# Transposing Q, K and the attention output by DMA instead of on TensorE in a hybrid attention and convolution block

## The edit

The K, Q and output transposes leave TensorE. SyncE issues a DMA that transposes instead: for K two per pair of tiles (128x256 each, into KT), for Q one per block (128x512, into QT), for the output one per block (128x512, into MIX). The PSUM copies go; the gate product reads and writes MIX in place, and comes later in VectorE's order, after the eviction of the block's first convolution projection. The input's transposes stay on TensorE.

```diff
+            def k_transpose(p):
+                sp.wait_ge(v_qb, p + 1)
+                for h in range(2):
+                    sp.dma_start_transpose(
+                        out=KT[:, h, p * 256:(p + 1) * 256].rearrange("p (t c) -> p t c", t=2),
+                        in_=QB[:, 2 * h:2 * h + 2, :].rearrange("p t d -> p (t d)")).then_inc(d_kt, 16)
+
+            def q_transpose(k):
+                sp.wait_ge(v_qb, NPAIR + k + 1)
+                if k == 0:
+                    sp.wait_ge(v_const, 1)
+                if k >= 2:
+                    sp.wait_ge(s_qk, NST * (k - 1))
+                sp.dma_start_transpose(out=QT[k % 2].rearrange("p (t c) -> p t c", t=4),
+                                       in_=QB[:, :, :].rearrange("p t d -> p (t d)")).then_inc(d_qt, 16)
+
+            def o_transpose(k):
+                h, qb = divmod(k, NQB)
+                sp.wait_ge(v_og, k + 1)
+                sp.dma_start_transpose(
+                    out=MIX[:, h, qb * 512:(qb + 1) * 512].rearrange("p (t c) -> p t c", t=4),
+                    in_=OGQ[:, 0, :]).then_inc(d_ot, 16)
...
-                if f >= 10 and f % 2 == 0:
-                    load_tabk((f - 6) // 2)
-            load_tabk(NPAIR - 2)
-            load_tabk(NPAIR - 1)
+                if f >= 8 and f % 2 == 0:
+                    k_transpose((f - 8) // 2)
+                    load_tabk((f - 8) // 2 + 2)
+            for p in range(NPAIR - 3, NPAIR):
+                k_transpose(p)
+                if p + 2 < NPAIR:
+                    load_tabk(p + 2)
             load_tabq(0)
-            for k in range(1, NBLK):
-                load_tabq(k)
-            sp.wait_ge(s_ga, NBLK)
-            load_xo(1)
+            q_transpose(0)
+            load_tabq(1)
+            for k in range(NBLK):
+                if k > 0:
+                    o_transpose(k - 1)
+                if k + 1 < NBLK:
+                    q_transpose(k + 1)
+                if k + 2 < NBLK:
+                    load_tabq(k + 2)
+                if k == NBLK - 2:
+                    sp.wait_ge(s_ga, NBLK)
+                    load_xo(1)
...
                 if s == 0:
-                    pe.wait_ge(v_qt, k + 1)
+                    pe.wait_ge(d_qt, 16 * (k + 1))
...
                     if half == 0:
                         wait_conv_read(pe, n0 - 2)
...
-                    if half == 4 and k > 0:
-                        wait_conv_read(pe, n0 - 1)
-                        o_transposes(k - 1, other)
                     q_project(k + 1, bank, half)
                 elif seg == 1:
                     if half == 0:
-                        if k > 0:
-                            pe.wait_ge(v_ma, k)
-                        else:
-                            wait_conv_read(pe, n0 - 1)
+                        wait_conv_read(pe, n0 - 1)
...
-            q_transposes(0, 4)
-
-            pe.wait_ge(v_gate, 1)
+
+            pe.wait_ge(d_kt, 32 * NPAIR)
             scores(0)
...
-            def ot_copy(k, bank):
+            def gate_product(k):
                 h, qb = divmod(k, NQB)
-                dve.wait_ge(s_ot, k + 1)
+                mix = MIX[:, h, qb * 512:(qb + 1) * 512]
+                dve.wait_ge(d_ot, 16 * (k + 1))
                 dve.wait_ge(v_gate, k + 1)
-                dve.tensor_tensor(out=MIX[:, h, qb * 512:(qb + 1) * 512], in0=PS[:, bank, :].bitcast(BF16)[:, 0:512],
-                                  in1=GATE[k % 2], op=ALU.mult).then_inc(v_ma, 1)
+                dve.tensor_tensor(out=mix, in0=mix, in1=GATE[k % 2], op=ALU.mult).then_inc(v_ma, 1)
...
                     normalise(k - 1)
                     conv_evict(n0 - 1)
-                    ot_copy(k - 1, seg_bank(k, 0 if k == NBLK - 1 else 1))
                 if k + 1 < NBLK:
                     qk_ms(NPAIR + k + 1)
                     q_post(k + 1, seg_bank(k, 0))
                     conv_evict(n0)
+                    if k > 0:
+                        gate_product(k - 1)
                     gate(k + 1, seg_bank(k, 2))
-                    qt_copy(k + 1, seg_bank(k, 2))
```

More of the change, by code:

```diff
@@ L240, in build_program @@
         d_y = [sem("d_y%d" % i) for i in range(3)]
+        d_kt = sem("d_k_tr")
+        d_qt = sem("d_q_tr")
+        d_ot = sem("d_o_tr")
         s_tr = sem("pe_front_tr")
         s_kv = sem("pe_kv")
-        s_kt = sem("pe_k_tr")
         s_conv = [sem("pe_cc"), sem("pe_cx"), sem("pe_cb"), sem("pe_gc")]
@@ L249, in build_program @@
         s_ga = sem("pe_ga")
-        s_qt = sem("pe_q_tr")
         s_qk = sem("pe_qk")
         s_pv = sem("pe_pv")
-        s_ot = sem("pe_o_tr")
         s_op = sem("pe_out")
@@ L259, in build_program @@
         a_v = sem("act_v")
-        a_kt = sem("act_kt")
         a_cc = sem("act_cc")
@@ L274, in build_program @@
         v_qb = sem("dve_qk_rope")
-        v_qt = sem("dve_qt")
         v_gate = sem("dve_gate")
@@ L362, in _ @@
             sp.dma_start(out=GFIN, in_=gfin_d).then_inc(d_gfin, 16)
-            sp.wait_ge(v_og, NBLK)
+            o_transpose(NBLK - 1)
             sp.wait_ge(v_ma, NBLK)
@@ L412, in kv_project @@
                 ins.then_inc(s_kv, 1)
[L414 to L433, removed]
             def token_major(w, k, bank, half):
@@ L504, in fill @@
                 n0 = SLOT0[k]
-                bank, other = seg_bank(k, seg), seg_bank(k, seg + 1)
+                bank = seg_bank(k, seg)
                 if seg == 0:
@@ L528, in fill @@
                         wait_conv_read(pe, n0)
-                    if half == 4:
-                        pe.wait_ge(v_gate, k + 2)
-                        q_transposes(k + 1, other)
                     conv_project(n0 + 1, range(2 * half, 2 * half + 2))
@@ L534, in fill @@
                     if half == 0:
-                        pe.wait_ge(v_qt, k + 2)
+                        pe.wait_ge(v_gate, k + 2)
                     if half == 4 and k in HALO_IN:
                         wait_conv_read(pe, n0 + 1)
-                        conv_halo(HALO_IN[k], other, 0)
+                        conv_halo(HALO_IN[k], seg_bank(k, seg + 1), 0)
                     conv_project(n0 + 2, range(2 * half, 2 * half + 2))
@@ L552, in _ @@
                         pe.wait_ge(v_halo, S1_HALO[f - 1] + 1)
-                    if f >= 6 and f % 2 == 0:
-                        pe.wait_ge(a_kt, (f - 6) // 2 + 1)
                     front_transposes(f + 1)
@@ L557, in _ @@
                     kv_project(f)
-                if f >= 5 and f % 2 == 1:
-                    pe.wait_ge(v_ht, min(f + 2, NFR))
-                    k_transposes((f - 5) // 2, 5)
                 for n in s1_slots(f):
@@ L570, in _ @@
                 q_project(0, 4, half)
-            pe.wait_ge(a_kt, NPAIR - 2)
-            k_transposes(NPAIR - 2, 5)
             wait_conv_read(pe, N1 - 4)
@@ L578, in _ @@
                 gate_project(0, 1, half)
-            pe.wait_ge(a_kt, NPAIR - 1)
-            k_transposes(NPAIR - 1, 5)
             wait_conv_read(pe, N1 - 3)
             conv_project(N1 - 1, range(KC))
-            pe.wait_ge(v_qn, NPAIR + 1)
-            q_transposes(0, 4)
-            pe.wait_ge(v_gate, 1)
+            pe.wait_ge(d_kt, 32 * NPAIR)
             scores(0)
@@ L597, in _ @@
                         fill(k, *divmod(hq, 8))
-                    if k == NBLK - 1 and s == 2:
-                        wait_conv_read(pe, NCONV - 2)
-                        o_transposes(k - 1, seg_bank(k, 0))
                     values(e)
@@ L608, in _ @@
                     pe.wait_ge(v_og, NBLK)
-                    pe.wait_ge(v_ma, NBLK)
                 else:
@@ L621, in _ @@
                         ins.then_inc(s_op, 1)
-                    if t == 0 and db == 1:
-                        pe.wait_ge(v_ma, NBLK - 1)
-                        o_transposes(NBLK - 1, 7)
                 ins.then_inc(s_op, 1)
@@ L670, in v_copy @@
                 act.copy(out=V1[:, :, 2 * p:2 * p + 2, 0:128], in_=src).then_inc(a_v, 1)
[L672 to L675, removed]
             def conv_evict(n):
@@ L721, in _ @@
                     front_square(f + 3)
-                if f >= 5 and f % 2 == 1:
-                    kt_copy((f - 5) // 2, 5)
             v_copy(NPAIR - 1)
@@ L727, in _ @@
             q_squares(0, 4)
-            kt_copy(NPAIR - 2, 5)
             conv_evict(N1 - 2)
             gate_tanh(0, 1)
-            kt_copy(NPAIR - 1, 5)
             conv_evict(N1 - 1)
@@ L839, in k_post @@
                 if p > 0:
-                    dve.wait_ge(s_kt, p)
+                    dve.wait_ge(d_kt, 32 * p)
                 X = QN[:, :].rearrange("p (h t s f) -> p h t s f", h=2, t=2, s=2)
@@ L854, in q_post @@
                 if k == 0:
-                    dve.wait_ge(s_kt, NPAIR)
+                    dve.wait_ge(d_kt, 32 * NPAIR)
                 else:
-                    dve.wait_ge(s_qt, k)
+                    dve.wait_ge(d_qt, 16 * k)
                 X = QN[:, :].rearrange("p (t s f) -> p t s f", t=4, s=2)
@@ L863, in q_post @@
```

(9 more changed lines are left out.)

## What the kernel has to compute

```python
hn = rmsnorm(h, norm_in)
proj = einsum('bsd,de->bse', hn, w_in)              # 2048 -> 6656
q, k, v, g_attn, cb, cc, cx, g_conv = split(proj)   # 1024, 256, 256, 1024, 4 x 1024
q = axial_rope(rmsnorm(q)) * 128 ** -0.5            # 8 heads of 128
k = axial_rope(rmsnorm(k))                          # 2 heads of 128, shared by 4 query heads each
attn = softmax(q @ k.T) @ v * silu(g_attn)          # bidirectional, over 4096 positions
u = cc * cx
conv = cb * (conv_b + sum(conv_w[j] * shift(u, j - 1) for j in range(3))) * silu(g_conv)
h = h + concat(attn, conv) @ w_out                  # 2048 -> 2048
return rmsnorm(h, norm_final)
```

## Baseline

| | |
|---|---|
| time, median of 3 runs | 1595.38 us (1594.69 to 1595.99) |
| profiled execution: its time | 1595.14 us |
| its span on the slowest core | 1593.6 us (cores 1590.3 to 1593.6) |
| granted TensorE clock, mean of a core | 0.995 to 0.998 |
| TensorE busy | 1523.3 us (96%) |
| ScalarE busy | 816.1 us (51%) |
| VectorE busy | 590.3 us (37%) |
| GpSimd busy | 114.9 us (7%) |
| first stage | about 0 to 305 us |
| blocks of attention | about 306 to 1372 us |
| table loads of Q on SyncE's queue | 256 KB, 2.7 us from issue to landing (median of 32) |

### One profiled run, no edit

The page is one execution under the profiler, slowest core; times in us unless marked ns, Lnnn a source line. Parts: engine busy times, 40 slices in busy tenths (PEclk is TensorE's granted clock), DMA queues, the critical chain, the costliest instruction groups (busy, mean ns, idle before and its releaser), DMA issues.

```text
span 1593.6 us, 32571 instructions; the slowest of 8 cores (1590.3 to 1593.6 us)
## 1 busy us (share of the span) xinstructions
PE 1523.3 (96%) x12368; PEld 905.9 (57%) x12368; DVE 590.3 (37%) x1185; ACT 816.1 (51%) x1170; POOL 114.9 (7%) x172
## 2 busy tenths in 40 slices
PE   3899999999999999999999999999999999999997
PEld 1455555566566666666666666666666665444443
DVE  3676668422421333124322243123322333233333
ACT  3555454355566556655666556655566567211111
POOL 1111111100000000000000000000000001000000
PEclk9899999999999999999999999999999999999999
DMA  9744553111110211211031321121103137333433
GB/s 240 203 154 140 139 165 84 35 28 34 35 21 8 48 21 28 47 22 21 8 67 21 61 48 24 26 47 22 21 8 67 21 60 147 119 144 148 159 143 122
DMA packets 27515, 117.64 MB, mean 74 GB/s; under 512 B 3426, under 2 KB 5730, under 8 KB 19042
## 3 DMA queue, kind: packets, MB, share of 16 engines
q1 hardware_dynamic: 17428, 79.86, 14.9%
q0 software_dynamic: 9936, 35.69, 13.2%
HBM read 134.45 MB, written 16.78 MB: 95 GB/s over the span
## 4 chain that ended last, share of the span: by engine, by line
PE 90%; DVE 4%; issue 2%; DMA 2%; ACT 1%; DVEq 0%; SPq 0%; POOLq 0%; ACTq 0%; POOL 0%
PE PS L465 28%; PE PS L498 14%; PE PS L617 14%; PE PS L485 13%; PE PS L454 7%; PE PS L410 6%; PE PS L438 5%; DVE OGQ L884 2%; PE PS L390 2%; DMA MIX<-x_own 1%; DMA MIX<-gin 1%; ACT PG L745 1%; PE PS L432 1%; PE PS L425 0%; PE PS L472 0%
## 5 line engine op out<-in xcount | busy, mean ns | idle before, releaser
L745 ACT ACTIVATE PG<-PS,SMALL 128x1024 bf16<-128x1024 f32 x512 | 569.7, 1114 | 413.7 <-PE PS L485 409.8
L465 PE MATMUL PS<-HN,WR 128*128 128x512 bf16 x1792 | 451.7, 379 | 0.0
L498 PEld LDWEIGHTS PS<-V,PG 128*128 128x128 bf16 x4096 | 269.6, 97 | 122.6 <-issue 26.3
L498 PE MATMUL PS<-V,PG 128*128 128x129 bf16 x4096 | 316.5, 220 | 16.3 <-DVE OGQ L884 13.2
L465 PEld LDWEIGHTS PS<-HN,WR 128*128 128x128 bf16 x1792 | 171.6, 98 | 192.5
L617 PE MATMUL PS<-HN,MIX 128*128 128x512 bf16 x768 | 176.2, 379 | 0.0
L485 PE MATMUL PS<-QT,KT 128*128 128x512 bf16 x512 | 152.8, 381 | 1.4 <-DVE QT L867 1.4
L485 PE MATMUL PS<-OGQ,KT 128*128 128x512 bf16 x512 | 152.3, 379 | 0.0
L438 PEld LDWEIGHTS PS<-WQA,HN 128*128 128x128 bf16 x2048 | 126.8, 98 | 28.6 <-issue 0.6
L438 PE MATMUL PS<-WQA,HN 128*128 128x128 bf16 x2048 | 139.8, 220 | 0.0
L454 PE MATMUL PS<-HN,WQA 128*128 128x512 bf16 x512 | 130.3, 379 | 0.0
(11 more groups left out here) (114 smaller groups left out, 1267.3 us busy)
## 6 DMA issues: line engine op xcount, KB each, us to landing
WR<-wcv POOLq DMA_DIRECT2D x28, 512.0 KB, 5.5
MIX<-x_own SPq DMA_DIRECT2D x11, 1024.0 KB, 7.3
MIX<-x_oth SPq DMA_DIRECT2D x11, 1024.0 KB, 5.0
WQA<-x_own SPq DMA_DIRECT2D x10, 1024.0 KB, 5.1
TAB<-tabq SPq DMA_DIRECT2D x32, 256.0 KB, 2.7
HN<-wout POOLq DMA_DIRECT2D x12, 512.0 KB, 12.8
WR<-x_own SPq DMA_DIRECT2D x6, 1024.0 KB, 5.0
WQA<-x_oth SPq DMA_DIRECT2D x5, 1024.0 KB, 6.0
```

The source lines that it names most:

```text
L465: ins = pe.matmul(out=PS[:, conv_bank(n), :], lhsT=WC[w_home(wi)][:, kc, :], rhs=HN[:, b, kc, :], start=(kc == 0), stop=(kc == KC - 1))
L498: ins = pe.matmul(out=PS[:, 4 + qt // 2, (qt % 2) * 256:(qt % 2) * 256 + 129], lhsT=PT[e % 3][:, i, qt * 128:(qt + 1) * 128], rhs=V1[:, h ...
L745: act.activation(out=PT[e % 3], in_=PS[:, 2 * (e % 2):2 * (e % 2) + 2, :], func=AF.Exp, bias=NEGB, scale=1.0).then_inc(a_ex, 1)
```

## Measured

Faster: a run takes 1.3% less time than it did.

The changed kernel takes 1574.61 us (median of four, three of them 1573.44 to 1575.41) against 1595.68 us before, measured beside it: 0.9866 of the time, 95% interval 0.9847 to 0.9886, so about 21 us less.

The account below looks back on a forecast made before the run. TensorE was taken to bound the kernel where the change acts: 1595.4 - 17.6 (transposes) - 9 (early wait) + 3 (idle at the change of stages) = about 1572 us, range 1564 to 1598 us.

Parts of the forecast that it names:

- each group of four transposes costs 0.22 us at the end: TensorE's stream in the attention part: removing 80 groups (16 K, 32 Q, 32 output) at 0.22 us each saves 17.6 us.
- the early wait: Middle of a block's first fill segment: TensorE's wait for a convolution eviction on VectorE, 9.2 us in 8 places; about 9 gained.
- its slack of 13 to 16 us: Block at 700 us: 16 us from rotated Q to first score matmul, 13 us from normalised output to gate product.
- three times a plain load's 2.7 us: DMA queue: a 256 KB table load lands in 2.7 us; a 128 KB transpose should fit even at three times that.
- The prediction's way to slower: Each of 31 blocks: a 20 us transpose makes TensorE wait about 4 us for Q, adding 124 us, about 1696 us.
- the change of stages: First Q, rotated at 304.1 us, scores at 306.2: a DMA of some 5 us adds about 3 us idle TensorE, once.
- The sum: Whole kernel: 1595.4 - 17.6 - 9 + 3 = about 1572 us.

## Afterwards

### Why the prediction was mostly right, and where it missed

The main cause of the 21 us: TensorE bounds the blocks of attention, and the change takes from its stream the transposes themselves (13 to 14 us when as many useless ones were added to the changed kernel) and a wait for VectorE that they had forced (9 to 11 us when it was put back). Some 5 to 7 us of the gain are given back in the last block, where one DMA transpose comes late.

**That each group of four transposes costs 0.22 us at the end (17.6 us for 80 groups): right in the blocks, not shown in the first stage.** With 62 groups of useless transposes added to the changed kernel (its last weight loads held, as below) the time rose by 13.2 us, and the stretch from the first score to the output projection by 14.0 us, 0.226 us a group. Just as many groups of Q and output left this stretch (the first Q and the last output lie outside it). For the 16 groups of K, in the first stage, no run tests the price. The Trainium skill (VectorE: DVE Perf Modes, "Rules for kernel authors") advises TensorE for a 128x128 transpose if its result may go to PSUM. Here the measurement decides otherwise: the DMA takes 2.4 us for four of them and TensorE 0.21 to 0.23 us, but the 2.4 us pass while TensorE multiplies, and TensorE's share did not.

**That 9 us come from the early wait: right.** To put the output's transposes into the next segment's PSUM bank, TensorE had to wait in the middle of a segment until VectorE had emptied that bank. With this wait alone put back, and no transpose with it, the kernel took 9.1 us more (11 us by the ratios) and the blocks 9.8 us, and the trace showed eight waits again, 8.3 us in all. Transposes and wait make 23.8 us (14.0 + 9.8) of the 25.0 us that a core whose last Q came in time gained in the blocks. The wait for the normalised output became 0.7 us shorter (13.1 to 12.4); about 0.5 us are not assigned.

**That a DMA transpose fits into its slack of 13 to 16 us, even at three times a plain load's 2.7 us: right in all blocks but one, and wrong in the one that sets the end.** This is the step that failed, in both of its sizes. The usual landing time was 2.4 to 2.7 us, and the Trainium skill (Advanced Engine Details and Errata, "X-Bar Transpose (TRN2)") holds transposing DMAs to be as fast as regular ones. The trace does not contradict it: a plain 256 KB load took 2.9 us (median), but that is twice the bytes of a Q, so no rate can be compared. What the estimate left out is the other load on the DMA engines. Behind two 512 KB weight loads Q took 5.0 to 8.7 us on cores 4 and 5, and behind four of them 11.2 to 14.0 us (15.4 us at most on another core), beyond three times 2.7 us and just within the 16 us read in a block in the middle of the kernel. In the last block, too, Q is issued 3.6 us after the first of four such loads, but four more follow it 8.2 us later, and the slack is only some 13 us (on core 5 from 1296.0 to 1309.1 us). Q landed after 11.4 to 12.0 us on four cores and after 17.8 to 19.1 us on the other four. The latter ran out of slack: TensorE stood still for 4.7 to 6.1 us, its granted clock on core 4 then was 0.50 in a stretch of 5 us and 0.82 in the next, the blocks took 8 us more, and such cores ended near 1571 us where the others ended near 1562. One such core is enough to set the time. With those eight weight loads held until Q had landed, it landed in 2.4 us on every core, the wait and the fall of the clock were gone, and the time was 0.9835 of before, not 0.9866. With only the residual load on SyncE's own queue held, the time stayed at 0.9881.

Why some cores got their Q after 12 us and others after 18 is not settled. On the cores with the late Q the transpose had also taken longer in the two earlier blocks with four loads ahead (13.4 to 15.4 us, on the others 11.2 to 13.5), so more of it was probably still to come when the second four loads began. That these loads made the difference is not shown: no run held them alone, and in the kernel with the residual load held the two ranges overlap. Nor does a run show why it is one core of each pair.

The prediction's way to slower, a transpose of 20 us in every block, thus nearly came true in one block on half of the cores, for another reason than a slow transpose.

**That the change of stages costs 3 us of idle TensorE: right in kind, too large.** The transpose of the first Q took 2.44 us, not the assumed 5. TensorE waited 4.0 us for it, where it had waited 2.6 us for rotation and copy: 1.4 us more. With the 16 groups of K gone (3.5 us at 0.22 us) the first scores could be expected about 2 us earlier; on core 5 they came 3.9 us earlier. But the cores of one execution differ by as much (302.4 to 306.2 us before), and the medians of the cores in the changed kernel and its four variants, which share their first stage, lie between 300.6 and 304.0 us, against 304.5 before. So what the first stage gained is not shown to better than some 3 us.

**The sum: 1572 us forecast, 1574.6 us measured.** With the late Q removed the change gained 26.4 us (1596.55 to 1570.16), where 23.6 us was forecast, and the late Q, which the sum did not have, took some 5 to 7 us of it back. The two errors nearly cancel, so that the sum came this close is in part luck.

### What to carry to other kernels

Where TensorE is busy throughout, as in these blocks, a transpose on it costs its full pace and also the waits that its PSUM bank forces on the stream; moved to a DMA, both go, as long as the result is not needed for some time. Read the slack of such a DMA, and its landing time, not in a typical stretch but where the DMA engines are fullest, and look at every core: a late landing on one of eight sets the time. A large prefetch that can start a few microseconds later should be issued behind the small transfer that the bounding engine waits for.

### What the runs showed of the hardware that was not expected

- A 64 KB and a 128 KB transposing DMA within the on-chip memory both landed in 2.4 us with no large load ahead of them, and each occupied SyncE's queue for 1.2 to 1.4 us (medians). The 96 of them account for the 44,000 new packets under 512 B (47458 - 3426): GpSimd's queue had 9936 packets before and after.
- Small transfers had no precedence over large ones of another queue: a 128 KB transpose from SyncE's queue took 2.4 us with no 512 KB load of GpSimd's ahead of it, 2.5 to 4.6 us behind one, 5.0 to 8.7 us behind two and 11.2 to 14.0 us behind four (cores 4 and 5), and up to 19.1 us where four more came behind it.
- A stall of 6 us of TensorE cost more than its length: the first two 128x512 matmuls after it took 587 and 634 ns, where they take 379 ns otherwise (granted clock 0.50 in that stretch), and core 4 lost 7.9 us to core 5 in this place (the issue of the last Q was 1.8 us apart, the start of the output projection 9.7 us).
